# Compressed keys and values of a sparse attention block: token positions multiplied two by two

**Profiler page.** The page is one execution under the profiler, slowest core; times in us unless marked ns, Lnnn a source line. Parts: engine busy times, 40 slices in busy tenths (PEclk is TensorE's granted clock), DMA queues, the critical chain, the costliest instruction groups (busy, mean ns, idle before and its releaser), DMA issues.

```text
span 3014.0 us, 41671 instructions
## 1 busy us (share of the span) xinstructions
PE 2973.0 (99%) x15414; PEld 2495.5 (83%) x15422; DVE 1501.3 (50%) x3021; ACT 803.1 (27%) x1755; POOL 1938.7 (64%) x2192
## 2 busy tenths in 40 slices
PE   9999999999999999999999999999999999999999
PEld 7888887888888878888888888888888888888887
DVE  3333334477740684777214746663334564674332
ACT  1111111322210453222102225652102213664110
POOL 6555554599987788999775862125777584122775
PEclk9999999999999999999999999999999999999999
DMA  4222222122232222232323321111324232111222
GB/s 169 93 88 91 93 100 73 56 98 95 95 100 96 77 84 77 98 98 96 110 94 120 98 91 50 29 36 64 98 98 140 91 110 66 36 43 36 91 98 91
DMA packets 70216, 261.47 MB, mean 87 GB/s; under 512 B 8320, under 2 KB 8832, under 8 KB 68224
## 3 DMA queue, kind: packets, MB, share of 16 engines
q1 hardware_dynamic: 65696, 232.81, 23.6%
q10 hardware_dynamic: 4320, 25.99, 2.4%
HBM read 251.43 MB, written 2.10 MB: 84 GB/s over the span
## 4 chain that ended last, share of the span: by engine, by line
PE 89%; POOL 5%; DVE 4%; issue 2%; ACT 1%; DMA 0%; DVEq 0%; ACTq 0%; SPq 0%; POOLq 0%
PE bank L400 23%; PE bank L402 23%; PE bank L401 23%; PE bank L1960 3%; POOL w_lo L2313 3%; PE bank L1945 2%; PE bank L708 1%; POOL w_hi L2309 1%; PE bank L427 1%; PE bank L440 1%; PE bank L432 1%; PE bank L428 1%; PE bank L1660 1%; PE bank L680 1%; PE bank L1926 1%
## 5 line engine op out<-in xcount | busy, mean ns | idle before, releaser
L2313 POOL TENSOR_TENSOR w_lo<-w_raw,w_hi 128x256 fp32r<-128x256 f32 x1728 | 1406.7, 844 | 36.1
L2309 POOL TENSOR_SCALAR w_hi<-w_raw 128x1024 fp32r<-128x1024 f32 x432 | 489.5, 1133 | 1008.4 <-PE bank L402 911.8
L400 PE MATMUL bank<-in_hi,w_hi 128*128 128x512 f32 x1408 | 554.8, 394 | 0.7 <-POOL w_lo L2313 0.7
L402 PE MATMUL bank<-in_hi,w_lo 128*128 128x512 f32 x1408 | 548.6, 390 | 0.0
L401 PE MATMUL bank<-in_lo,w_hi 128*128 128x512 f32 x1408 | 547.8, 389 | 0.0
L400 PE MATMUL bank<-z_hi,w_hi 128*128 128x512 f32 x976 | 393.0, 403 | 0.4 <-POOL w_lo L2313 0.4
L402 PE MATMUL bank<-z_hi,w_lo 128*128 128x512 f32 x976 | 382.1, 391 | 0.0
L401 PE MATMUL bank<-z_lo,w_hi 128*128 128x512 f32 x976 | 381.6, 391 | 0.0
L402 PEld LDWEIGHTS bank<-in_hi,w_lo 128*128 128x128 f32 x1408 | 264.3, 188 | 56.0
L400 PEld LDWEIGHTS bank<-in_hi,w_hi 128*128 128x128 f32 x1408 | 264.5, 188 | 53.2 <-issue 1.1
L401 PEld LDWEIGHTS bank<-in_lo,w_hi 128*128 128x128 f32 x1408 | 264.6, 188 | 52.7
(11 more groups left out here) (441 smaller groups left out, 5164.9 us busy)
## 6 DMA issues: line engine op xcount, KB each, us to landing
w_raw<-in_units SPq DMA_DIRECT2D x434, 512.0 KB, 3.4
bias<-in_bias ACTq DMA_DIRECT2D x8, 1152.0 KB, 5.2
o_all<-in_cmp_w ACTq DMA_DIRECT2D x4, 2048.0 KB, 8.2
x_res<-in_x ACTq DMA_DIRECT2D x4, 512.0 KB, 7.8
mem_in<-in_mem ACTq DMA_DIRECT2D x2, 1024.0 KB, 9.2
nsa_q_hi<-nsa_q_hi SPq DMA_DIRECT2D x16, 128.0 KB, 2.4
nsa_q_lo<-nsa_q_lo SPq DMA_DIRECT2D x16, 128.0 KB, 2.3
out<-x_res ACTq DMA_DIRECT2D x4, 512.0 KB, 2.6
```

Source lines behind the costliest of these rows:

```text
L400: pe.matmul(out, hi[:, w], rh, start=start and n == 0, stop=False)
L402: last = pe.matmul(out, lo[:, w], rh, start=False, stop=stop and n == len(tiles) - 1)
L2309: d = c.s.unit_hi.on(pool.tensor_scalar(c.w_hi[s][:, :], c.w_raw[s][:, :], 1.0, 0.0, ALU.mult, ALU.add))
L2313: last = pool.tensor_tensor(c.w_lo[s][:, w], c.w_raw[s][:, w], c.w_hi[s][:, w].bitcast(F32), ALU.subtract)
```

**Starting point.**

| | us |
|---|---|
| median of 3 runs | 3014.93 (3010.83 to 3015.19) |
| span of the profiled execution | 3014.0 |
| TensorE busy (PE) | 2973.0 (99%) |
| GpSimd busy (POOL) | 1938.7 (64%) |
| VectorE busy (DVE) | 1501.3 (50%) |
| ScalarE busy (ACT) | 803.1 (27%) |
| chain that ended last | PE 89%, POOL 5%, DVE 4%, issue 2%, ACT 1% |

**Reference program.**

```python
def _compress(x, pe, w1, w2):                      # x: (1, 512, 2, 64)
    r = NSA_CMP_LEN // NSA_CMP_STRIDE              # 32 // 16
    n_chunk = T // NSA_CMP_STRIDE
    n_cmp = n_chunk - r + 1                        # 31
    ch = x.reshape(B, n_chunk, NSA_CMP_STRIDE, G, dk)
    blk = jnp.concatenate([ch[:, i:i + n_cmp] for i in range(r)], axis=2)
    blk = blk + pe[None, None, :, None, :]
    flat = blk.transpose(0, 1, 3, 2, 4).reshape(B, n_cmp, G, NSA_CMP_LEN * dk)
    return jax.nn.silu(flat @ w1) @ w2             # w1: 2048 x 128, w2: 128 x 64
...
    k_c = _rmsnorm(_compress(_rope(k_c, pos), pe_k, w1_k, w2_k), k_g[0])
    v_c = _compress(v_c, pe_v, w1_v, w2_v)
```

**Patch.** Two neighbouring token positions share one product of 128 full rows: the upper 64 rows hold a group's features, the lower 64 rows the same shifted by one token, made by four DMAs a side from ScalarE's queue. The first-layer weights are laid out by pairs (128 x 2048 instead of 128 x 4096), the zeroing of `xw` goes, and the adds become four of 128 x 248 instead of four of 64 x 496. All three engines begin the keys' compression three slots later, and the values' another two slots later.

```diff
+CMP_M = CMP_L // 2
...
-        self.w1 = flat[:, 0:CMP_L * P]
-        self.xw = flat[:, CMP_L * P:CMP_L * (P + 2 * NC)].rearrange("p (l n) -> p l n", l=CMP_L)
+        self.w1 = flat[:, 0:CMP_M * P]
+        self.kd = [flat[:, CMP_M * P + g * T:CMP_M * P + (g + 1) * T] for g in range(2)]
+        pairs = CMP_M * P + 2 * T
+        self.xw = flat[:, pairs:pairs + CMP_M * 2 * NC].rearrange("p (l n) -> p l n", l=CMP_M)
...
         if m == 2:
-            dve.memset(c.hid[:, :, NC:NCP], 0.0)
-            c.s.dve_step.on(dve.memset(c.xw[:, :, :], 0.0), ("blank", layer))
+            c.s.prepared.on(dve.memset(c.hid[:, :, NC:NCP], 0.0), ("hid_blank", layer))
...
-    for l in range(CMP_L):
-        m = pe.matmul(b[:, 0:2 * NC], c.w1[:, l * P:l * P + P], c.xw[:, l, :], start=l == 0, stop=l == CMP_L - 1)
+    for l in range(CMP_M):
+        m = pe.matmul(b[:, 0:2 * NC], c.w1[:, l * P:l * P + P], c.xw[:, l, :], start=l == 0, stop=l == CMP_M - 1)
...
+def cmp_delay(steps):
+    for _ in range(steps):
+        yield
...
 def pe_compressed(pe, c, layer):
+    yield from cmp_delay(CMP_WAIT[0])
...
+    yield from cmp_delay(CMP_WAIT[1])
     yield from pe_compress(pe, c, layer, 1)
...
+CMP_WAIT = (3, 2)
+
+def act_shift(act, c, layer, which):
+    if which:
+        act.wait_ge(*c.s.prepared["xw", layer, 0])
+        act.wait_ge(*c.s.evicted["z", layer, 1])
+    else:
+        act.wait_ge(*c.s.roped[layer, 0])
+    for g in range(2):
+        src = c.kc[which][g * HD:(g + 1) * HD, :]
+        c.s.shifted.on(act.dma_start(c.kd[g][0:HD, :], src), by=16)
+        c.s.shifted.on(act.dma_start(c.kd[g][HD:P, 0:T - 1], src[:, 1:T]), (layer, which), 16)
...
 def act_compressed(act, c, layer):
     cb = c.bank[5]
+    yield
+    act_shift(act, c, layer, 0)
+    yield from cmp_delay(CMP_WAIT[0] - 1)
     yield from act_compress(act, c, layer, 0)
...
+    act_shift(act, c, layer, 1)
     yield
     yield
+    yield from cmp_delay(CMP_WAIT[1])
     yield from act_compress(act, c, layer, 1)
...
 def dve_compress(dve, c, layer, which):
...
+    dve.wait_ge(*c.s.shifted[layer, which])
+    half_m = CMP_M // 2
     for g in range(2):
-        rows = slice(g * HD, (g + 1) * HD)
         for half in range(2):
-            x = c.kc[which][rows, half * CMP_S:half * CMP_S + NC * CMP_S].rearrange("p (n l) -> p l n", l=CMP_S)
-            e = c.cols[rows, layer, pe_col + half * CMP_S:pe_col + (half + 1) * CMP_S].unsqueeze(2).to_broadcast([HD, CMP_S, NC])
-            m = dve.tensor_tensor(c.xw[rows, half * CMP_S:(half + 1) * CMP_S, g * NC:(g + 1) * NC], x, e, ALU.add)
+            x = c.kd[g][:, half * CMP_S:half * CMP_S + NC * CMP_S].rearrange("p (n l two) -> p two l n", l=half_m, two=2)[:, 0, :, :]
+            e = c.cols[:, layer, pe_col + half * half_m:pe_col + (half + 1) * half_m].unsqueeze(2).to_broadcast([P, half_m, NC])
+            m = dve.tensor_tensor(c.xw[:, half * half_m:(half + 1) * half_m, g * NC:(g + 1) * NC], x, e, ALU.add)
...
 def dve_compressed(dve, c, layer):
+    yield from cmp_delay(CMP_WAIT[0])
     yield from dve_compress(dve, c, layer, 0)
...
+    yield from cmp_delay(CMP_WAIT[1])
     yield from dve_compress(dve, c, layer, 1)
...
-            w1.append(two(f[name][layer].reshape(CMP_L, HD, P).transpose(1, 0, 2).reshape(HD, CMP_L * P)))
+            w1.append(f[name][layer].reshape(CMP_M, P, P).transpose(1, 0, 2).reshape(P, CMP_M * P))
```

More of the change, by code:

```diff
@@ L35 @@
 NCP = NC + 1
-LAYER_COLS = 2 * DC + 9 + 2 * CMP_L + P + HD
-C_NORM, C_MEMNORM, C_GAINS, C_PE, C_W2 = 0, DC, 2 * DC, 2 * DC + 9, 2 * DC + 9 + 2 * CMP_L
+CMP_M = CMP_L // 2
+LAYER_COLS = 2 * DC + 9 + 2 * CMP_M + P + HD
+C_NORM, C_MEMNORM, C_GAINS, C_PE, C_W2 = 0, DC, 2 * DC, 2 * DC + 9, 2 * DC + 9 + 2 * CMP_M
 G_NSA_Q, G_CMP_K, G_SEL_K, G_WIN_K, G_FOX_Q, G_FOX_K, G_MEM_Q, G_MEM_K, G_FOX_BIAS = range(9)
@@ L86, in __init__ @@
         self.out_stored = new("out_stored")
-        self.halves_moved = new("halves_moved")
+        self.halves_moved, self.shifted = new("halves_moved"), new("cmp_source_shifted")
         self.piece_hi, self.piece_split = new("piece_hi_by_act"), new("piece_split_by_vector")
@@ L1697, in act_compress @@
     if not which:
-        act.wait_ge(*c.s.dve_step["blank", layer])
+        act.wait_ge(*c.s.prepared["hid_blank", layer])
     c.s.act_step.on(act.activation(c.hid[:, :, 0:NC], c.bank[5][:, 0:2 * NC].rearrange("p (g n) -> p g n", n=NC), ACT.Copy, scale=0.5), ("cmp", layer, which))
@@ L1726, in dve_compress @@
 def dve_compress(dve, c, layer, which):
-    pe_col = C_PE + CMP_L * which
+    pe_col = C_PE + CMP_M * which
     if which:
         dve.wait_ge(*c.s.compressed[layer, 0])
[L1730 to L1733, removed]
+    dve.wait_ge(*c.s.shifted[layer, which])
+    half_m = CMP_M // 2
     for g in range(2):
-        rows = slice(g * HD, (g + 1) * HD)
         for half in range(2):
-            x = c.kc[which][rows, half * CMP_S:half * CMP_S + NC * CMP_S].rearrange("p (n l) -> p l n", l=CMP_S)
-            e = c.cols[rows, layer, pe_col + half * CMP_S:pe_col + (half + 1) * CMP_S].unsqueeze(2).to_broadcast([HD, CMP_S, NC])
-            m = dve.tensor_tensor(c.xw[rows, half * CMP_S:(half + 1) * CMP_S, g * NC:(g + 1) * NC], x, e, ALU.add)
+            x = c.kd[g][:, half * CMP_S:half * CMP_S + NC * CMP_S].rearrange("p (n l two) -> p two l n", l=half_m, two=2)[:, 0, :, :]
+            e = c.cols[:, layer, pe_col + half * half_m:pe_col + (half + 1) * half_m].unsqueeze(2).to_broadcast([P, half_m, NC])
+            m = dve.tensor_tensor(c.xw[:, half * half_m:(half + 1) * half_m, g * NC:(g + 1) * NC], x, e, ALU.add)
     c.s.prepared.on(m, ("xw", layer, which))
@@ L2481, in _layout_two @@
         two = lambda v: np.concatenate([v, v], axis=0)
+        by_pair = lambda v: np.concatenate([v[:, 0::2], v[:, 1::2]], axis=0)
         fb = np.zeros(P, np.float32)
@@ L2488, in _layout_two @@
             _cols(f["norm_g"][layer]), _cols(f["mem_norm_g"][layer]), np.stack(one, axis=1),
-            two(f["cmp_pe_k"][layer].T), two(f["cmp_pe_v"][layer].T),
+            by_pair(f["cmp_pe_k"][layer].T), by_pair(f["cmp_pe_v"][layer].T),
             f["cmp_w2_k"][layer], f["cmp_w2_k"][layer], f["cmp_w2_v"][layer]], axis=1))
         for name in ("cmp_w1_k", "cmp_w1_v"):
-            w1.append(two(f[name][layer].reshape(CMP_L, HD, P).transpose(1, 0, 2).reshape(HD, CMP_L * P)))
+            w1.append(f[name][layer].reshape(CMP_M, P, P).transpose(1, 0, 2).reshape(P, CMP_M * P))
     half = HD // 2
```

**Estimate beforehand.** The prediction took TensorE's order of work to set the pace up to slot 10 and GpSimd's split from slot 11; 7.2 + 0.4 + 5 - 3.4 = 9 us less gave 3005.5 us, range 2993 to 3014.

**Effect.** Slower: a run takes 0.70% more time than it did.

| | before | after |
|---|---|---|
| median | 3012.88 us (4 runs) | 3031.85 us (4 runs, 3030.16 to 3035.20) |
| ratio to before, 95% interval | | 1.0070 (1.0057 to 1.0083) |
| span of the profiled execution | 3014.0 us | 3030.8 us |
| TensorE at half clock, in the two projection stages | 17.1 us | 44.4 us |

The time before was measured again beside the changed kernel. Of 17 runs of the kernel before that were taken later, beside the experiments, one took 3710.8 us at a mean granted clock of 0.746 and is left out, seven at 0.998 or 0.999 have a median of 3009.1 us, and nine at 0.995 to 0.997 one of 3015.7 us; the profiled execution (0.996) is like the nine.

A forecast was written before the change was run, and what follows sets the result against it.

The forecast's parts named there:

- Halving the products takes 3.6 us off each of the keys' compressions: Keys' products, now at slot 8, where TensorE sets the pace: 3.6 us less a layer, 7.2 us in all.
- The values' products cost nothing in slot 14, since GpSimd's split sets the pace there: Values' products, moved from slot 9 to 14: no cost, as GpSimd's split was taken to bound from slot 11.
- The adds take about half as long, and their lateness costs GpSimd 1.7 us a layer: VectorE's adds and the keys' norm chain move where busy VectorE slows GpSimd: 1.7 us a layer, 3.4 us lost.
- In slot 9 TensorE waits for VectorE's factor chains nearly as long as the products lasted; 0.2 us gained a layer: Slot 9, values' products gone: TensorE waits for the second factor chain's result, gaining only 0.2 us a layer.
- 5 us of half clock come back: Shorter products avoid part of 8.7 us lost to half clock: 5 us back, though slot 9's wait may lower it.
- a way to a slower kernel, at 3023 us: Half clock from slot 9's wait, 7 us a layer; VectorE holding GpSimd and banks, 5 us a layer more; slower: chance 0.06.

**Why the prediction was wrong.**

The main cause: the change moves the values' products from slot 9 of the projections, where they covered a chain on VectorE, to slot 14, where TensorE itself sets the pace, and puts VectorE's adds that make their input right in front of them. The stretch from slot 14 to slot 15 grows by 11.07 us in layer one and 11.03 in layer two, 22.1 us in all, more than the whole loss of 17 us in the span. Moving only these adds two slots earlier brought 15.3 of the 19 us back (3016.6 against 3031.85 us), and the products in slot 14 still cost 3.6 us a layer there. With the paired products left in the old slots the kernel took 3004.8 us, 0.27% faster than before (ratio 0.9973, 0.9961 to 0.9985); with the delays alone and no pairs, 3054.5 us.

The steps, one by one:

- **Halving the products takes 3.6 us off each of the keys' compressions.** Right: 32 instructions take 3.76 us where 64 took 7.34. Slots 5 to 9 are 15.0 us shorter over both layers: 7.2 us are the products, and most of the rest is the half clock that the profiled execution before had there.
- **The values' products cost nothing in slot 14, since GpSimd's split sets the pace there.** This is the step that failed. It took a GpSimd that was busy for all of a window of 4 us (1692 to 1696 us) for a bound. The line on GpSimd's split in the list of TensorE's waits of the kernel before, layer one, shows otherwise (total, times, longest, in us):

```profile
PE bank L400 <- POOL w_lo L2313: 0.2, 1, 0.2
```

TensorE waited for GpSimd once, for 0.2 us, in the whole of layer one's stage. GpSimd was just in step with slots whose pace TensorE set. Windows from the sums of squares at slot 15 to those at slot 23, first of the kernel before, then of the changed one (GpSimd's busy time is the fifth, 38.63 and 35.34 us):

```profile
1702.70:1742.00 39.30, 39.04 (x242) 34.68 (x241) 24.59 (x42) 6.19 (x14) 38.63 (x43) 1.00 0.41 130
```

```profile
1709.60:1748.60 39.00, 39.00 (x244) 34.81 (x242) 19.58 (x36) 6.59 (x15) 35.34 (x41) 1.00 0.28 95
```

GpSimd needs 3.3 us less in the second window, as it had run ahead, and from sums to sums the slots take 38.25 us against 38.46: what they gain is the wait of 0.2 us. With the adds made two slots earlier TensorE had no wait and full clock at slot 14, GpSimd was busy for 4.92 of 5 us, and the slot was still longer by the products. In layer one the stretch from slot 14 to 15 took 3.76 us before and 14.83 after, 10.54 with the wait filled by small products on data that nobody reads, and 7.34 with the adds early. So of the 11.07 us, 3.58 are the products, 3.2 the wait and 4.3 the half clock.

- **The adds take about half as long, and their lateness costs GpSimd 1.7 us a layer.** The price was looked for in the wrong place. Four adds took 4.05 us in VectorE's slot 13, where GpSimd's split ran beside them nearly all the time, and 2.05 us in slot 11 of layer one, with GpSimd idle, when they were made two slots earlier. In slot 13 they start behind a rotation, so the products waited 2.94 us for them. The slots after 15, where GpSimd should have been slowed, took 0.5 us less in all.
- **In slot 9 TensorE waits for VectorE's factor chains nearly as long as the products lasted; 0.2 us gained a layer.** The mechanism was right: it waited 3.85 and 1.58 us there. The size was not: slots 9 to 12 are 4.9 us longer a layer. The clock falls in the wait (0.50 from 1660.5 to 1667 us), and the compressed keys' spread in slot 11 waits 2.33 us for VectorE, where it had no wait before. With the waits of slots 9 and 14 filled by the small products this stretch was 1.8 us shorter in layer one and 0.4 us longer in layer two; with the delays alone and no pairs it was 3.7 and 3.3 us longer than before.
- **5 us of half clock come back.** The opposite happened: 17.1 us at half clock became 44.4. The fall inside the keys' products went, as hoped, but in layer one a shorter fall came behind them (0.51 from 1650 to 1653.5 us, no wait ahead of it), and each layer has three more with waits (slots 9, 11 and 14). Filling the waits of slots 9 and 14 left 20.5 us and gave 7.4 us back in the trace. The Trainium skill, "TensorE: Matmul & The Clock Gate", section "Terms", puts the penalty at the throttled time times the share of pulses lost. By that, 23.9 us less at half clock would be worth 12 us, an estimate that is above the 7.4 us measured. Part of the half clock lay in time when TensorE was waiting anyway: over the stretches at half clock it was busy for 36.7 of 44.4 us, and for 18.5 of 20.5 us with the waits filled. Half of that difference in busy time is 9.1 us, an estimate from these windows; the filled kernel also has a wait of 1.5 us for VectorE in slot 11 of layer two that is 0.3 us in the changed kernel.

The prediction also named a way to a slower kernel, at 3023 us: the wait at slot 9 brings the clock to half in both layers, and a crowded VectorE holds GpSimd and the banks. The half clock came. VectorE was crowded, but what it held up was TensorE (2.33 us in slot 11, 2.94 us in slot 14) and not GpSimd, and the products of slot 14 were counted as free here too. The terms of the forecast add to 9.2 us, which from 3014.93 us gives 3005.7 and not 3005.5 us; nothing hangs on it.

What stays open: how the 4.9 us between slots 9 and 12 divide between the keys' later steps and the missing products of slot 9. No run moved one without the other.

**What to carry to other kernels.**

Whether an engine bounds a stretch is read from the waits of the engine that it feeds, not from its busy share or its share of the chain that ended last: GpSimd was busy for 38.63 of 39.30 us here, had 5% of the chain, and held TensorE up for 0.2 us in a stage. Two engines in step can each look like the bound. Work that covers another engine's chain is nearly free where it stands and need not be free elsewhere, so before moving it ask what waits become bare in the old place and who sets the pace in the new one. A step's input should be made some slots ahead of it: a wait of 3 us ahead of products of few columns cost another 4 us through the clock.

**What the runs showed of the hardware.**

- Waits of TensorE of 2.3 to 4.7 us, next to products of few columns, came with a fall of the granted clock to 0.50. In the changed kernel it stayed there for up to 10.2 us, and the values' 32 instructions took 7.09 us instead of 3.76; with 64 of them (the delays alone) the half clock lasted 20.5 us and they took 13.91 us. The wait of 2.2 us in slot 11 of that kernel came with no fall. Small products on data that nobody reads, put into the wait, kept the grant at 1.00 through the products of slot 14.
- The clock also fell without a wait: in the kernel before, within 64 instructions of 62 columns between which the trace shows none (11.31 us instead of 7.34), and the same 64 kept full clock at slot 9 of the same execution.
- The same four VectorE adds (128 x 248, float32) took from 2.05 us, in slot 11 with GpSimd idle, to 4.05 us, in slot 13 beside GpSimd's split. One of them takes 0.57 or 0.58 us with GpSimd idle and mostly 0.97 to 1.29 us beside the split. Those of 64 x 496 took 1.0 us with GpSimd idle (the delays alone) and 1.34 to 1.44 us at slot 4 of the kernel before, beside the split, so pairing does save VectorE time.
- ScalarE's four DMA issues for a shift took 0.47 to 0.73 us each on its queue in slot 9 of the changed kernel, 2.5 us together, and ScalarE's next activation started right behind them.
